# Modulation columns by PE transposes, with the four partial rows summed on VectorE

## What was changed

The eight picking matmuls of a part become eight PE transposes of the same `rowbuf` tiles, four to a bank, so a part takes two banks of the ring where it took one. VectorE reads of each transposed tile the four partial columns per stream with a reduction straight from PSUM and writes four tiles' sums to `modT`, twice per part; for scales a second instruction adds 1 in place, behind a wait on the reduction. The functions that read `modT` wait for the second half.

```diff
@@ the plan of the banks
         elif c % 2:
-            BK.add(("modT", l, c // 2), "dve")
+            for h2 in range(2):
+                BK.add(("modT", l, c // 2, h2), "dve")
@@ TensorE, fold
             elif half:
-                key = ("modT", l, part)
-                BK.wait_free(pe, key)
                 BK.wait_drained(pe, ("mod", l, c))
-                for k in range(KT):
-                    mm = pe.matmul(BK.bank(key)[:, 2 * k:2 * k + 2], rowbuf[:, k * P:(k + 1) * P], pick,
-                                   start=True, stop=True)
-                mm.then_inc(filled, 1)
+                for h2 in range(2):
+                    transposes(("modT", l, part, h2), [rowbuf[:, (4 * h2 + n) * P:(4 * h2 + n + 1) * P] for n in range(4)])
@@ ScalarE and VectorE, modulated
-            BK.wait_drained(act, ("modT", l, part + 1))
+            BK.wait_drained(act, ("modT", l, part + 1, 1))
...
-            BK.wait_drained(dve, ("modT", l, part + 1))
+            BK.wait_drained(dve, ("modT", l, part + 1, 1))
@@ VectorE, fold
             if c % 2 and part not in (2, 5):
-                key = ("modT", l, part)
-                src = take(key)[:, 0:16]
-                dst = modT[:, l, part].rearrange("p k s -> p (k s)")
-                BK.drained_by(TS(dst, src, 1.0 if part in (1, 4) else 0.0, None, ALU.add), key)
+                for h2 in range(2):
+                    key = ("modT", l, part, h2)
+                    src = take(key).rearrange("p (k q n) -> p k n q", k=4, q=4)[:, :, 0:NS, :]
+                    dst = modT[:, l, part, 4 * h2:4 * h2 + 4, :]
+                    if part in (1, 4):
+                        own.link(V.tensor_reduce(dst, src, AX, ALU.add))
+                        BK.drained_by(TS(dst, dst, 1.0, None, ALU.add), key)
+                    else:
+                        BK.drained_by(V.tensor_reduce(dst, src, AX, ALU.add), key)
```

## The program it belongs to

```python
def ada_params(cond, w, b):
    m = jnp.einsum('nd,de->ne', jax.nn.silu(cond), w) + b
    return [t[:, None, :] for t in jnp.split(m, 6, axis=-1)]

def modulate(x, shift, scale):
    return x * (1 + scale) + shift
...
    for l in range(DEPTH):                        # DEPTH = 2
        mp = ada_params(cond_ctx, mod_w[l], mod_b[l])
        ms = ada_params(c, mod_w[l], mod_b[l])
        hp = modulate(xp, mp[0], mp[1])           # ahead of the mixer
        hs = modulate(xs, ms[0], ms[1])
        ...                                       # mixer, gated by parts 2
        # modulate(.., parts 3, 4) ahead of the experts, gated by parts 5
```

## Where the time went without the edit

| what | before |
|---|---|
| time, median of 3 runs | 951.58 us (947.37 to 952.71) |
| span of the profiled execution | 951.5 us |
| PE busy | 860.1 us (90%) |
| PE weight loads | 533.4 us (56%) |
| VectorE (DVE) busy | 490.2 us (52%) |
| ScalarE (ACT) busy | 195.7 us (21%) |
| DMA | 226.85 MB, mean 238 GB/s |
| product with `mod_w` (L804), PE busy | 52.2 us, 384 records |

### One profiled run, no edit

The page is one execution under the profiler, slowest core; times in us unless marked ns, Lnnn a source line. Parts: engine busy times, 40 slices in busy tenths (PEclk is TensorE's granted clock), DMA queues, the critical chain, the costliest instruction groups (busy, mean ns, idle before and its releaser), DMA issues. The chain is left out here.

```text
span 951.5 us, 14713 instructions
## 1 busy us (share of the span) xinstructions
PE 860.1 (90%) x5392; PEld 533.4 (56%) x5392; DVE 490.2 (52%) x1271; ACT 195.7 (21%) x546; POOL 42.0 (4%) x62
## 2 busy tenths in 40 slices
PE   3999989999999989988799978899989987999893
PEld 1787865777777776484344535444555652544351
DVE  1244588887864674776233527011265771532246
ACT  0125631222211221121011101101462210110110
POOL 1000140000000000000000000000000000000000
PEclk9999999999999999999899989999979998999997
DMA  9931269475364401089989791933200599989961
GB/s 365 415 166 67 89 251 407 183 258 191 138 225 178 184 23 45 22 334 419 423 335 396 286 411 39 373 144 144 111 1 0 214 422 421 375 344 404 422 267 44
DMA packets 29071, 226.85 MB, mean 238 GB/s; under 512 B 4105, under 2 KB 4521, under 8 KB 8033
## 3 DMA queue, kind: packets, MB, share of 16 engines
q1 hardware_dynamic: 25504, 214.57, 56.2%
q0 software_dynamic: 3520, 11.66, 3.8%
HBM read 286.74 MB, written 2.39 MB: 304 GB/s over the span
## 5 line engine op out<-in xcount | busy, mean ns | idle before, releaser
L1270 PE MATMUL ps<-arena 128*32 128x512 f32 x960 | 114.9, 628 | 25.5 <-DMA arena<-in_w_exp 23.1
L1455 ACT ACTIVATE arena<-ps 128x256 f32<-128x256 f32 (+1 forms) x122 | 47.9, 429 | 229.1 <-PE ps L833 136.2
L1270 PEld LDWEIGHTS ps<-arena 128*32 128x32 f32 x960 | 31.5, 115 | 105.2 <-issue 74.3
L1324 PE MATMUL ps<-arena 128*128 128x512 f32 x192 | 83.3, 592 | 3.1 <-issue 2.4
L917 PE MATMUL ps<-arena 128*128 128x256 f32 x368 | 81.6, 380 | 1.6 <-ACT arena L1463 1.6
L917 PEld LDWEIGHTS ps<-arena 128*128 128x128 f32 x368 | 69.0, 189 | 14.2 <-ACT arena L1463 1.8
L1235 PEld LDWEIGHTS ps<-arena 128*128 128x128 f32 x544 | 62.9, 193 | 17.7 <-issue 11.0
L1235 PE MATMUL ps<-arena 128*128 128x128 f32 x544 | 66.5, 280 | 4.2 <-DVE arena L2324 4.2
L1024 PE MATMUL ps<-arena 128*128 128x192 f32 x320 | 65.0, 351 | 3.7 <-issue 1.3
L1024 PEld LDWEIGHTS ps<-arena 128*128 128x128 f32 x320 | 55.2, 200 | 19.1 <-issue 11.8
L2418 DVE TENSOR_SCALAR arena<-arena 128x256 f32<-128x256 f32 x15 | 4.4, 296 | 118.6 <-ACT arena L1672 118.1
(11 more groups left out here) (340 smaller groups left out, 1146.5 us busy)
## 6 DMA issues: line engine op xcount, KB each, us to landing
arena<-in_w_exp SPq DMA_DIRECT2D x180, 1024.0 KB
arena<-in_mod_w SPq DMA_DIRECT2D x24, 2048.0 KB, 7.8
arena<-in_od_in_w SPq DMA_DIRECT2D x6, 2048.0 KB, 9.8
arena<-in_ev_in_w SPq DMA_DIRECT2D x5, 2048.0 KB, 28.4
arena<-in_ev_out_w SPq DMA_DIRECT2D x2, 2048.0 KB, 7.5
arena<-gate_rows POOLq DMA_DIRECT2D x8, 512.0 KB, 5.8
arena<-in_ln POOLq DMA_DIRECT2D x4, 1024.0 KB, 10.2
arena<-in_od_out_w SPq DMA_DIRECT2D x2, 2048.0 KB, 7.3
```

Source lines behind the costliest of these rows:

```text
L1270: mm = pe.matmul(ps[32 * c:32 * c + 32, 6, :], xg[:, k, 32 * c:32 * c + 32], EW[:, c, k * 512:(k + 1) * 512], start=(k == 0), stop=(k == K ...
L1324: mm = pe.matmul(BK.bank(key), hT[:, k, s * T:(s + 1) * T], slot(("odin", c))[:, k, :], start=(k == 0), stop=(k == KT - 1))
L1455: BK.drained_by(A(out, take(key)[:, 0:n], ACT.Copy), key)
```

## Timing with the edit

Faster: a run takes 0.55% less time than it did.

| what | before | after |
|---|---|---|
| time, median of 22 runs each, measured together | 952.81 us (947.37 to 957.88) | 948.01 us (941.48 to 952.21) |
| ratio, 95% interval | | 0.9945 (0.9933 to 0.9958) |
| span of the profiled execution | 951.5 us | 947.3 us |

By the ratio the change makes the kernel 0.55% faster, 5.2 us of 952.81. The scatter matters here: single runs of either kernel are spread over some 10 us, so two traces, one of each kernel, are read for where time moves, and not for how much of it arrives at the end.

What follows compares the result with a forecast made beforehand. The prediction took the tensor engine (PE) as the limit of the WKV stage, busy 49.45 of 50 us. Its terms, 4.9 + 0.5 + 0.8 - 1.8 = 4.4 us less, gave 947.2 us, between 943.0 and 951.5.

Steps and rivals of the forecast that it cites:

- 0.81 us of PE per part: WKV stage: a fold's 1.84 us of PE becomes 1.03 us by eight transposes, 4.9 us less for six fillers.
- VectorE's price: WKV stage: a 32-column reduction takes 0.2 us; shifts cost 0.2 us more, scales 0.6 us, 2.4 us for six parts.
- 1.8 us handed back: WKV stage: VectorE's added work, another bank per part and fillers hiding less latency return 1.8 of the 4.9 us.
- the rival of the forecast: WKV stage: six parts' reductions, ahead of the recurrence's drains, each hold PE about 1.5 us; about 955 us; slower: chance 0.07.
- The step that failed: WKV stage: the length of PE's stream counts nearly microsecond for microsecond, so 0.81 us less per fold, 4.9 us for six.
- 1.3 us at the start: Ahead of the first projection: two parts folded by transposes save 0.5 us for part 1 and some 0.8 for part 0.
- the stages behind move up whole: Experts' stages behind the WKV stage: untouched, they move up whole, so the 4.4 us less reaches the program's end.

Runs made afterwards that it cites:

- the repeat: The whole change measured once more, unchanged, in the same rounds and on the same chip as the fillers alone: 945.99 us, 0.9924 of the kernel before.
- the fillers alone: Kernel before with only the six recurrence-stage parts folded by transposes and VectorE sums: 943.51 us, ratio 0.9889; measured again beside the whole change, 945.51 us, 0.9924.
- the start alone: Kernel before with only the two parts at the program's start folded by transposes and VectorE sums, six fillers still by matmuls: 954.14 us, ratio 0.9985.

## Afterwards

### Why the prediction was right, and what it lacked

947.2 us was predicted, a ratio of 0.995 to the 951.58 us it started from; 948.01 us was measured, a ratio of 0.9945 (0.9933 to 0.9958) to the kernel before.

**The main cause is PE's shorter stream in the recurrence stage, and fewer falls of its clock come second.** Between 170 and 220 us PE is busy for 49 of 50 us, before and after. A fold by eight two-column matmuls left 16 records and took 1.84 us; eight transposes leave 8 records, and one filler is 0.83 us shorter in the trace. Without what the clock took, the stage was 237.5 us long before, and 233.6 to 234.2 us in four executions with transposes in its six fillers, 3.3 to 3.9 us less. With each transpose run twice, so that a fold is as long again while the two banks and VectorE's sums stay, it was 237.9 us. In the trace that undoes the stream's gain, and tells it from a gain by the order of banks or by VectorE.

In the times it undoes only part: the kernel with each transpose run twice took 951.8 us, 0.9968 (0.9945 to 0.9992) of the kernel before, so some 3 us stay gained with a stream of the old length. The granted clock goes with that. It was 0.965 on average over the 22 runs of the changed kernel, 0.966 with each transpose run twice, and 0.967 to 0.968 in the runs of the repeat and of the fillers alone; it was 0.962 in the runs of the kernel before, 0.962 with the start alone changed, and 0.950 with the filler matmuls doubled. How the 5.2 us divide between stream and clock is not settled to better than about 2 us; that the clock carries what the doubled transposes left is argued from these figures, as no run holds the clock alone.

**Held: 0.81 us of PE per part, 4.9 us for six fillers.** The forecast took it from rows of other transposes; the filler showed 0.83 us.

**Held: VectorE's price.** The forecast put 0.2 us on a reduction of 32 columns; 188 ns was measured.

**Nearly held: 1.8 us handed back.** The forecast took this much off the 4.9 us for VectorE's added work and for fillers that hide less of its latency. The stage without its clock became 3.3 to 3.9 us shorter, so 1.0 to 1.6 us of the 4.9 came back. PE's waits on VectorE and ScalarE of 0.2 us and more add up to 9.0 us of the stage in the trace before (0.5 us in the stretch from 170 to 220 us that the forecast went by) and to 10.6 us in the one after. None of them is put down to the new reductions; the rival of the forecast, that each part's reductions hold PE by about 1.5 us and the kernel gets slower, did not come. The largest single piece is a wait of 1.09 us behind the fourth filler, where PE wants a bank that VectorE is still reading for another purpose. With each transpose run twice, and so the same order of banks, that wait is 0.22 us, so most of it comes from PE arriving there earlier. That the second bank per part is what turned the ring onto this bank is argued from the order of the banks, and was not tried by itself.

**The step that failed: the sum had no term for PE's clock.** The forecast counted a fold by its own duration, and took what runs behind it as unchanged. In the kernel before, the clock fell to 1.2 GHz right behind one of the six folds and took 1.7 us from the matmuls that followed. With the start alone changed, and so the same six matmul folds, it fell behind two; with the filler matmuls doubled, behind five of six, and that kernel paid 11.8 us of clock on top of 8.8 us of stream. Right behind folds by transposes it fell in none of 30 (five executions of six fillers), the doubled transposes among them. Falls further on came in every version: the one 2.8 us behind the sixth fold of the changed kernel, at the end of a run of 64-column matmuls, comes at the same place in the kernel before. The changed kernel lost 1.8 us less to the clock in the stage than the one before (5.0 against 6.8), which is the one fall. Three other executions with eight transposes per filler lost 3.3 or 3.4 us: there one fall fewer came also behind runs of 64-column matmuls that every version has, and which sometimes end in a fall and sometimes do not. From traces alone that part can't be credited to the change; the clocks of all the runs, 0.962 against 0.965 to 0.968, leave room for it.

The Trainium skill's "TensorE: Matmul & The Clock Gate", Part 4 (PE-mode transpose), gives about 275 ns for a 128x128 bf16 transpose within a kernel and says that the full clock does not engage in transpose mode. This case's trace has the same duration for float32 (273 ns median) and differs from the second in the setting measured: in the stage, 2.4 GHz held through every fold by transposes and right behind it, while falls came behind two-column and 64-column matmuls.

**In the traces about right, in the times not resolved: 1.3 us at the start.** The forecast took 1.3 us for the two parts that are folded ahead of the first projection. In three traces with transposes there, the first projection starts at 36.5 to 36.9 us; in the four with matmuls there, at 37.3 to 38.5, as the first loads land differently. On average that is 1.5 us. In time, the start alone gave 0.9985 (0.9962 to 1.0008), which holds 1.3 us as well as nothing, and the whole change was no faster than the fillers alone, 0.9924 both. So no part of the measured gain is shown to come from the start.

**Held, within the scatter: the stages behind move up whole.** The two traces first seem to say otherwise. The changed kernel was 7.2 us ahead at the end of the recurrence stage and 4.2 us at the end of the program; on the way it waited longer for weights, and ran more of the next matmuls at the lower clock (6.17 us for 32 records against 5.06). The last such wait of the first layer's experts, before and then after:

```profile
561.22 5.06 PE L1270 MATMUL ps<-arena 128*32 128x512 f32 x32 [6.14 <-DMA arena<-in_w_exp]
```

```profile
555.28 6.17 PE L1267 MATMUL ps<-arena 128*32 128x512 f32 x32 [7.42 <-DMA arena<-in_w_exp]
```

From the end of the stage to the end of the span the eight traces need 572.1 to 578.8 us, 575.8 before and 578.8 in this trace after; with the filler matmuls doubled, 20.5 us later at that point, 576.0. No relation to how early the stage ends can be seen in them. That it is scatter of the weight loads is argued from the waits and not shown; a second execution of the changed kernel was 9.0 us ahead at the end of the stage and 9.3 at the end of the program.

So the forecast of 4.4 us less came close to the 5.2 us measured partly by luck. The stream gave 3.3 to 3.9 us where the forecast had 3.1 (4.9 less 1.8), the start 1.5 us in the traces and nothing sure in the times where it had 1.3, and the clock at least the 1.7 us of one fall where it had nothing. These pieces make 6.5 to 7.1 us; the 22 runs showed less than that, and the repeat, at 0.9924, some 7 us.

### What to carry to other kernels

Where PE never idles, count the records of a small operation and what follows it, not only its busy time: in this kernel eight float32 matmuls that stream two columns cost as much as sixteen transposes of 128, and a fall of the clock behind them cost 1.7 us where the fold itself took 1.84. A filler that hides another engine's latency can be shortened while that engine keeps up; watch for the bank or buffer that the new order now meets too early. And where loads scatter a run by several microseconds, find the gain in the stage, split it into clock and stream, and use traces of several versions to see that what lies behind only moves.

### What the runs showed of the hardware

- Running the two-column matmuls of six fillers twice cost 20.6 us in the stage, over half of it (11.8 us) by PE's clock at 1.2 GHz on the matmuls behind. PE had no idle time there: it was busy for 4.00 of 4 us in the slice in which the clock fell. Running the transposes twice brought no fall right behind any fold.
- The same series of 64-column matmuls of the recurrence is followed by sixteen 192-column records that take 2.88 us in one place and 4.55 us in another of one execution, by the clock alone. Which places are hit differs from trace to trace (behind the sixth filler at 308 us in the kernel before, at 248 us with the fillers alone), and so traces of kernels with the same fillers differ by up to 1.7 us in what the clock takes of the stage (5.0 against 3.3). What decides it is not shown.
- A transpose of a 128 x 128 float32 tile left one record, where a float32 matmul of the same tile with two columns left two (128 records for 64 matmuls).
